# Three weight splits, an output product's banks, the first input chunks and the final store of a two-block transformer kernel are put in another order

### What does this kernel compute?

```python
def first_block(x, ...):                       # 512 tokens, width 1024
    h = rms_norm(x, norm_mix[i])
    z = h @ w_in[i]                            # pool input u, and q, k, v of 8 heads of 64
    y_pool = multiscale_pool(u, w_pool[i], pool_scale[i])
    y_attn = neighbourhood_attention(q, k, v, q_norm[i], k_norm[i], rpb[i])
    x = x + jnp.concatenate([y_pool, y_attn], axis=-1) @ w_out[i]
    x = x + expert_choice_ffn(rms_norm(x, norm_ffn[i]), w_router[i], w_gate[i], w_up[i], w_down[i])
    g = jax.nn.sigmoid(rms_norm(x, norm_ple[i]) @ w_ple_gate[i])
    return x + g * rms_norm(p[i] @ w_ple_proj[i], norm_ple_post[i])

def second_block(x, c, ...):
    x = gmlp_layer(x, c, ...)
    kv_groups = shared_kv(x, c, ...)
    return dilated_layer(x, c, kv_groups, ...)  # ends in x + gate * (y @ w_out)
```

### What was edited?

- The slab copies of ScalarE inside attention stand at the end of items 0, 4, 9 and 13 (before: 1, 5, 9, 13), VectorE's splits of the same slabs in items 1, 5, 10 and 14 (before: 1, 5, 9, 13).
- The pooled and output products take their banks from bank 1 on instead of bank 0, so the first output tile writes bank 5 and not bank 4, which holds the last attention output.
- The first two input chunks are made together, by passes: all high*high products of both (as the high parts of the norm come), then those with the low activations, then those with the low weights. VectorE makes the norm's low parts before the first slab's split, and ScalarE's Silu of the small vector c comes after the norm's high parts.
- The fourth head's sum of squares is made between the halves of the value product, and its root and final scaling stand ahead of the next slab's split.
- The output is stored in five parts: the left column half at once, and the right half by row tiles as each is done.

```diff
--- before.py
+++ after.py
@@ -343,6 +343,9 @@
 
         HEADS1 = (4, 5, 8, 9, 6, 7, 10, 11)
         BEHIND = (6, 7, 10, 11, 0, 1, 2, 3)
+
+
+        COPY_IN, SPLIT_IN = (0, 4, 9, 13), (1, 5, 10, 14)
         ITEMS1 = [(c, t) for c in range(H1 // 2) for t in range(NT)]
         N1 = len(ITEMS1)
 
@@ -351,12 +354,13 @@
             return BEHIND[i // 2] if 0 < i < N1 and i % 2 == 1 else None
 
         for k, j in enumerate(HEADS1[:4]):
-            note(("in", j), "head")
+
+            note(("in", j), "head", 6 if k == 0 else None)
             if k:
                 note(("inss", HEADS1[k - 1]), "act")
+        note(("inss", HEADS1[3]), "act")
         for t in range(NT):
             note(("v", t), "act")
-        note(("inss", HEADS1[3]), "act")
         for i in range(N1 + 1):
             if i in (0, 14):
                 note(("ada", i // 14), "dve", 7)
@@ -374,7 +378,7 @@
                 note(("in", j), "head" if j >= 4 else "act", 5 + i // 2 % 2)
             if i and i % NT == 0:
                 note(("ot1", i // NT - 1), "lo", 4)
-        ring[0] = 0
+        ring[0] = 1
         for g in range(4):
             note(("pool", g), "lo")
         for h in range(2):
@@ -773,9 +777,14 @@
                         sp.wait_ge(freed["dve"], fills[("am", g - 2, 1)][2])
                     sp.dma_start(BS[g % 2][:, :], bc(a["a_b_spatial_2"], g * P, P)).then_inc(s_bs[g % 2], 16)
                 load(n)
-            sp.wait_ge(x_upd, 32)
-            sp.dma_start(out[0].rearrange("(t p) d -> p t d", p=P), X[:, :, :]).then_inc(s_store, 16)
-            sp.wait_ge(s_store, 16)
+
+            rows_out = out[0].rearrange("(t p) d -> p t d", p=P)
+            sp.wait_ge(x_upd, 28)
+            sp.dma_start(rows_out[:, :, 0:512], X[:, :, 0:512]).then_inc(s_store, 16)
+            for t in range(NT):
+                sp.wait_ge(x_upd, 29 + t)
+                sp.dma_start(rows_out[:, t, 512:D], X[:, t, 512:D]).then_inc(s_store, 16)
+            sp.wait_ge(s_store, 16 * (NT + 1))
 
 
         @block.gpsimd
@@ -949,12 +958,42 @@
             pe.wait_ge(s_const, 16)
             pe.wait_ge(s_init, 4)
             norm(0)
-            for k, j in enumerate(HEADS1[:4]):
-                fm_chunk(W_IN[j // 2], j % 2, ("in", j), AH, AL, 0 if k == 0 else None)
-                if k:
-                    head_squares(("inss", HEADS1[k - 1]), k - 1, blocks64)
-            tm_unit(W_V[0], [("v", t) for t in range(NT)], AH, AL)
-            head_squares(("inss", HEADS1[3]), 3, blocks64)
+            def first_chunks():
+
+                w = W_IN[HEADS1[0] // 2]
+                banks = {}
+
+                def products(c, kc, weights, x, start=False, stop=False):
+                    cols = slice(kc * 256 + c * P, kc * 256 + (c + 1) * P)
+                    return mm(banks[c][:, :], weights[:, cols], x[:, kc, :], start=start, stop=stop)
+
+                pe.wait_ge(hi_ready, w + 1)
+                for n in range(KD + 2):
+                    if n < KD:
+                        pe.wait_ge(f_hi, n + 1)
+                    for c, kc in ((0, n), (1, n - 2)):
+                        if kc == 0:
+                            banks[c] = begin(("in", HEADS1[c]), ends_next=False)
+                        if 0 <= kc < KD:
+                            products(c, kc, WHI[w % 2], AH, start=(kc == 0))
+                for kc in range(KD):
+                    pe.wait_ge(f_lo, kc + 1)
+                    for c in range(2):
+                        products(c, kc, WHI[w % 2], AL)
+                pe.wait_ge(lo_ready, w + 1)
+                for c, j in enumerate(HEADS1[:2]):
+                    for kc in range(KD):
+                        last = products(c, kc, WLO[w % 2], AH, stop=(kc == KD - 1))
+                    ends(("in", j))
+                    last.then_inc(filled, 1)
+
+            first_chunks()
+            head_squares(("inss", HEADS1[0]), 0, blocks64)
+            for k, j in enumerate(HEADS1[2:4], 2):
+                fm_chunk(W_IN[j // 2], j % 2, ("in", j), AH, AL)
+                head_squares(("inss", HEADS1[k - 1]), k - 1, blocks64)
+            tm_unit(W_V[0], [("v", t) for t in range(NT)], AH, AL,
+                    between=lambda: head_squares(("inss", HEADS1[3]), 3, blocks64))
 
             def in_step(s):
 
@@ -1487,7 +1526,7 @@
                             sp = SP1[j % 4][:, 0:n]
                             act.wait_ge(freed["dve"], fills[("a1s", i, x)][2])
                             nc.scalar.activation(sp, sp, ACT.Exp, bias=NM[x], scale=-1.0, accum_out=RS[j % 4]).then_inc(a_exp, 1)
-                        if i % 4 == 1:
+                        if i in COPY_IN:
                             split_upto(W_IN[BEHIND[i // 2] // 2] + 1)
 
             tables = nc.scalar.preload_act_table
@@ -1496,19 +1535,21 @@
             act.wait_ge(s_init, 4)
             split_upto(0)
             act.wait_ge(freed["dve"], 1)
-            nc.scalar.activation(CSIL, pcol("c_2", 0, KD), ACT.Silu).then_inc(s_csil, 1)
             norm_hi(0)
             split_upto(1)
+            nc.scalar.activation(CSIL, pcol("c_2", 0, KD), ACT.Silu).then_inc(s_csil, 1)
+            tables(ACT.Sqrt)
             for k, j in enumerate(HEADS1[:4]):
                 if k == 2:
                     split_upto(W_V[0][0])
                 head_square(("in", j), k)
                 if k:
                     head_std(("inss", HEADS1[k - 1]), k - 1, HD1, ("in", HEADS1[k - 3]) if k >= 3 else None)
+            split_upto(W_V[0][1])
+            head_std(("inss", HEADS1[3]), 3, HD1, ("in", HEADS1[1]))
             split_upto(W_V[0][1] + 1)
             for t in range(NT):
                 nc.scalar.copy(V1[:, t, :], take(("v", t))[:, :]).then_inc(freed["act"], 1)
-            head_std(("inss", HEADS1[3]), 3, HD1, ("in", HEADS1[1]))
             nc.scalar.preload_act_table(ACT.Exp)
             attention1()
             ot1_hi(3)
@@ -1904,7 +1945,6 @@
             dve.wait_ge(freed["dve"], 1)
             ts(QG1, pcol("q_norm"), HD1 ** -0.5, None, ALU.mult).then_inc(s_cols, 1)
             ts(QG2, pcol("b_q_norm_g_2"), P ** -0.5, None, ALU.mult).then_inc(s_cols, 1)
-            split_upto(0)
             norm_lo(0)
             split_upto(1)
             dve.wait_ge(s_cols, 2)
@@ -1920,8 +1960,9 @@
                     split_upto(W_V[0][0])
                 if k:
                     in_final(HEADS1[k - 1])
+            split_upto(W_V[0][1])
+            in_final(HEADS1[3])
             split_upto(W_V[0][1] + 1)
-            in_final(HEADS1[3])
 
             dve.wait_ge(s_bias, 16 * 2)
             def ot1_lo(c):
@@ -1961,7 +2002,7 @@
                     in_final(j, 0)
                 if i > 1 and i % NT == 1:
                     ot1_lo(i // NT - 1)
-                if i < N1 and i % 4 == 1:
+                if i in SPLIT_IN:
                     split_upto(W_IN[BEHIND[i // 2] // 2] + 1)
                 if i in (0, 3, 7, 11):
                     fold(len(folded))
```

### What did one profiled run look like?

One profiled execution on the slowest core, in us unless ns is written; L12 is line 12 of the kernel. 1 busy time (PEld: TensorE's weight loads), 2 busy tenths in 40 slices (PEclk: granted clock), 3 DMA queues, 4 the chain that ended last, 5 costly groups with the idle time before them and its releaser, 6 DMA issues.

```text
span 2051.4 us, 22608 instructions
## 1 busy us (share of the span) xinstructions
PE 1920.8 (94%) x9097; PEld 1142.4 (56%) x9097; DVE 841.5 (41%) x1258; ACT 576.0 (28%) x894; POOL 37.1 (2%) x40
## 2 busy tenths in 40 slices
PE   7989899999999899899998998999999999999998
PEld 6656633332333333223323377888888788778786
DVE  5885621111111111111111166466565676876453
ACT  4463510000000000000000055443133434357651
POOL 1023000000000000000000000000000000000000
PEclk9999999999999999999999999999999999999999
DMA  8422399999999999999999954545354222211101
GB/s 264 165 93 99 151 429 427 429 428 428 428 429 429 428 429 428 428 429 429 428 428 429 422 182 146 187 145 187 110 170 155 72 93 82 82 62 42 42 22 41
DMA packets 104534, 528.13 MB, mean 257 GB/s; under 512 B 6935, under 2 KB 52821, under 8 KB 79765
## 3 DMA queue, kind: packets, MB, share of 16 engines
q1 hardware_dynamic: 101844, 520.55, 63.2%
q0 software_dynamic: 1008, 3.52, 0.8%
q10 hardware_dynamic: 1616, 3.15, 0.4%
HBM read 524.97 MB, written 2.23 MB: 257 GB/s over the span
## 4 chain that ended last, share of the span: by engine, by line
PE 68%; DMA 21%; DVE 6%; ACT 4%; issue 1%; ACTq 0%; DVEq 0%
DMA w_expert<-in_w_up 21%; PE bank L1138 11%; PE bank L1127 8%; PE bank L888 5%; PE bank L911 5%; PE bank L889 5%; PE bank L890 5%; PE bank L913 5%; PE bank L912 5%; PE bank L1100 3%; PE bank L930 1%; DVE full L1853 1%; PE bank L1350 1%; DVE w_lo L1788 1%; PE bank L1319 1%
## 5 line engine op out<-in xcount | busy, mean ns | idle before, releaser
L1127 PE MATMUL bank<-w_expert,chosen 128*64 128x512 f32 x2048 | 468.4, 598 | 60.8 <-DMA w_expert<-in_w_up 44.0
L1127 PEld LDWEIGHTS bank<-w_expert,chosen 128*64 128x64 f32 x2048 | 136.8, 136 | 373.6 <-issue 270.7
L2053 DVE TENSOR_TENSOR x_res<-x_res,bank 128x512 f32<-128x512 f32 x136 | 87.2, 684 | 424.0 <-PE bank L1148 403.9
L1788 DVE TENSOR_TENSOR w_lo<-raw,w_hi 128x2048 fp32r<-128x2048 f32 x75 | 171.9, 2292 | 151.6 <-ACT w_hi L1397 151.5
L1138 PE MATMUL bank<-w_expert,hidden_t 128*64 128x512 f32 x1024 | 226.8, 595 | 4.6 <-ACT hidden_t L1581 4.6
L1397 ACT CAST w_hi<-raw 128x2048 fp32r<-128x2048 f32 x75 | 142.9, 1905 | 148.8 <-PE bank L913 132.0
L888 PE MATMUL bank<-act_hi,w_hi 128*128 128x512 f32 x424 | 173.5, 409 | 0.1
L889 PE MATMUL bank<-act_lo,w_hi 128*128 128x512 f32 x424 | 166.1, 392 | 0.0
L890 PE MATMUL bank<-act_hi,w_lo 128*128 128x512 f32 x424 | 166.1, 392 | 0.0
L2075 DVE TENSOR_TENSOR hidden_rows<-gate_silu,bank 128x512 f32<-128x512 f32 x32 | 20.6, 684 | 350.3 <-PE bank L1127 350.3
L1138 PEld LDWEIGHTS bank<-w_expert,hidden_t 128*64 128x64 f32 x1024 | 75.7, 137 | 132.4 <-issue 123.0
(11 more groups left out here) (304 smaller groups left out, 2469.7 us busy)
## 6 DMA issues: line engine op xcount, KB each, us to landing
w_expert<-in_w_gate SPq DMA_DIRECT2D x64, 2048.0 KB, 35.3
w_expert<-in_w_up SPq DMA_DIRECT2D x64, 2048.0 KB, 32.4
w_expert<-in_w_down SPq DMA_DIRECT2D x64, 2048.0 KB, 34.1
raw<-in_a_w_in SPq DMA_DIRECT2D x24, 1024.0 KB, 6.5
raw<-in_b_w_in SPq DMA_DIRECT2D x16, 1024.0 KB, 5.3
raw<-in_a_ada_w SPq DMA_DIRECT2D x12, 1024.0 KB, 5.2
raw<-in_b_ada_w SPq DMA_DIRECT2D x12, 1024.0 KB, 6.5
raw<-in_kv_ada_w SPq DMA_DIRECT2D x8, 1024.0 KB, 5.3
```

What stands on the lines that cost most here:

```text
L1127: last = mm(PS[b0 + n][HALF[x], :], XE[:, k % 4, HALF[k // 4]], WE[place][:, c0:c0 + 512], start=(k == 0), stop=(k == KD - 1), skip_group_ ...
L1788: tt(WLO[w % 2][:, :], RAW[slot(n_of["W"][w])][:, :], WHI[w % 2][:, :].bitcast(F32), ALU.subtract).then_inc(lo_ready, 1)
L2053: tt(part, part, ps[:, :], ALU.add).then_inc(d_add, 1)
```

### How fast was the old version?

| what | before |
|---|---|
| time, median of 3 runs | 2055.8 us (2055.24 to 2059.15) |
| time of the profiled execution | 2053.2 us |
| span of the profile | 2051.4 us |
| PE busy | 1920.8 us (94%) |
| DVE busy | 841.5 us (41%) |
| ACT busy | 576.0 us (28%) |
| chain that ended last, by engine | PE 68%, DMA 21%, DVE 6%, ACT 4% |

### What did the forecast say?

The prediction took TensorE to set the pace until the expert weights stream. Start 1.5, attention 8, output product 2 and store 3.5 summed to 15 us saved, giving 2040.8 us, range 2036 to 2046.

### What happened to the run time?

The kernel now needs 1.0% less time.

The changed kernel takes 2035.07 us (median of 4 executions, 2034.45 to 2039.08) against 2056.44 us of the kernel before in the same comparison: ratio 0.9898, 95% interval 0.9884 to 0.9912, so 18 to 24 us less. Executions of the kernel before spread from 2053.0 to 2060.0 us over the comparisons of this study, and its traced one, 2053.2 us, is among the shortest, while the traced one of the changed kernel, 2035.62 us, is close to its median. So the two spans differ by only 17.6 us (2051.4 to 2033.8), and that is what two traces can account for.

A forecast was written before the change was run, and what follows sets the result against it.

The forecast's parts named there:

- the attention term of the sum: Attention: TensorE's waits for VectorE's probabilities, 11.2 us in nine waits, shrink by 8 us with copy and split in different items.
- The store's term: End of kernel: 7.0 us from the whole store's issue to the end; an eighth should take 3 to 4, 3.5 saved.
- That time saved early reaches the end whole: First 200 us: TensorE sets the pace and gates the expert loads, so time saved there should reach the end whole.
- the low clock only as a danger of the change: Attention: a new wait leaves TensorE at low clock, 192 input products cost 46 us, giving 2087 us; slower 0.02.
- Start, 1.5 us forecast: Input transposes: with table load and weight split behind the norm's pieces, they start near 16.6 instead of 18.1, 1.5 us saved.
- Banks, 2 us forecast: Output product: its first bank no longer waits for the last read of the attention output; 2 of 2.2 us gained.

### Why was the prediction too small?

The time fell by more than was forecast: 2035.07 us where 2040.8 with a range of 2036 to 2046 was given. The main cause, and the largest part of the 21 us, is attention, where TensorE no longer waits for VectorE to split a weight slab: with the two tuples of items moved and nothing else, the kernel took 2046.7 us instead of 2054.4 (interval of the gain 4.7 to 10.5 us), and TensorE's waits for the probabilities fell from 11.2 to 4.1 us. The step that failed is the attention term of the sum, 8 us: it counted TensorE's waits alone and put the stretches of half clock behind them at nothing, where attention became 9.5 us shorter in the two traces compared and 10.8 us on average over eight. The store's term was sized too small as well (3.5 us for 4.6), and a new wait of 0.7 us ahead of attention was counted as nothing.

- **That time saved early reaches the end whole** held. The first gather of the experts came 13.4 us earlier, and 1788 us later the last sum was still 13.0 us earlier. The loads of the expert weights moved along: the first was issued at 182.8 us instead of 195.6.
- **Attention, 8 us forecast, 9.5 us in the traces.** The idea was right: VectorE stood idle for ScalarE's copy and then subtracted for 2.29 us, both ahead of the probabilities that TensorE needed. The timeline of the kernel before shows it at the third such place, with the longest of the waits:

```profile
133.02 1.89 ACT L1397 CAST w_hi<-raw 128x2048 fp32r<-128x2048 f32 x1
...
138.42 0.55 PE L996 MATMUL bank<-const_early,s 128*128 128x128 f32 x3 [2.97 <-DVE s L1939]
```

  With the split an item on, the waits of all nine places fell from 11.2 to 3.9 us, 7.3 us, a little less than the 8 forecast. The rest, 2.2 us, was not in the sum. Most of it is TensorE's clock. The stretch around the end of attention in the kernel before, and then in the changed kernel (stretch; us; busy us and count of PE, PEld, DVE, ACT, POOL; granted clock; DMA share; GB/s):

```profile
154.00:179.00 25.00, 20.39 (x128) 14.53 (x126) 13.78 (x29) 12.77 (x26) 11.03 (x10) 0.93 0.11 24
```

```profile
154.00:179.00 25.00, 23.59 (x130) 17.36 (x130) 12.49 (x22) 10.37 (x19) 12.83 (x10) 1.00 0.14 46
```

  25 us at 0.93 give away 1.75 us; from 69 to 154 us the two traces have the same clock (0.94, then 1.00). These two traces show too little of it. Eight kernels were traced, five with the slabs' copies and splits in the items of the kernel before (old) and three with them in the new items. From the first product ahead of attention to its last group of products with the values, the same work of TensorE in each, they took:

  | kernel | copies and splits | attention, us | waits for the probabilities, us | granted clock |
  |---|---|---|---|---|
  | before | old items | 107.6 | 11.2 | 0.97 |
  | store alone changed | old items | 109.8 | 10.9 | 0.94 |
  | banks alone changed | old items | 110.0 | 11.0 | 0.94 |
  | start alone changed | old items | 112.1 | 11.0 | 0.91 |
  | changed, attention put back | old items | 109.3 | 11.0 | 0.94 |
  | attention alone changed | new items | 100.4 | 4.1 | 0.97 |
  | attention and banks changed | new items | 98.4 | 5.0 | 1.00 |
  | changed | new items | 98.1 | 3.9 | 0.98 |

  That is 109.8 us on average with the old items and 99.0 with the new ones. The waits hardly differ among the first five; the clock does, and the kernel before, whose rows the forecast was added up from, happened to be traced in the execution of the five that lost least to it. With only the two tuples put back in the changed kernel, the waits grew by 7.1 us and attention by 11.3: a wait of TensorE can cost twice, once as a wait and once as products at half clock behind it. The forecast used the low clock only as a danger of the change, and not as something that the waits of the kernel before were already paying for. In its "Part 1" on the clock gate the page "TensorE: Matmul & The Clock Gate" of the Trainium skill says that the throttled state is the default and activity releases it; the table goes with that, as the clock is 0.91 to 0.97 with 11 us of waits in attention and 0.97 to 1.00 with 4 to 5.
- **Store, 3.5 us forecast, 4.6 measured.** That a part of 256 KB, an eighth of the output, takes 3 to 4 us was scaled from a 1 MB load at 5.3 us. The parts landed in 2.0 us, and the end came 2.4 us behind the last sum instead of 7.0. The Trainium skill's page "DMA: Bandwidth & Descriptors" gives in "Anatomy of one DMA — SWDGE (gpsimd) path" a fit of about 2.0 us and 436 GB/s; for 256 KB and 2 MB that is an estimate of 2.6 and 6.8 us, 4.2 us saved. The traces' 2.0 and 6.6 us are close to it, on another kind of queue than the fit was made on.
- **Start, 1.5 us forecast, 1.3 kept.** Moving the table load and the first split behind the norm's pieces brought 2.2 us by the end of the second chunk (the sum of squares there began at 31.9 to 33.2 us in the five traces with the old start and at 30.1 to 30.5 in the three with the new one). 0.9 us went again: with the fourth head's sum of squares moved ahead, TensorE stood 0.72 us for ScalarE's last copy of the values, which that product had covered. The forecast counted nothing there. With this part alone the kernel took 2054.2 us against 2054.4, no difference.
- **Banks, 2 us forecast, 2.3 measured.** The output product followed 0.59 us behind attention and not 2.90.
- **The base.** By the two traces the parts add up to 17.6 us, and from the 2055.8 us that the sum started at that is 2038.2 us, inside the range. The medians differ by 21.4 us. With attention's average of 10.8 us for the 9.5 of the pair the parts make 18.9 us, a time of 2036.9; the last 1.8 us stay open. The kernel before had medians of 2054.4, 2056.4 and 2058.5 us in three comparisons, and its traced execution, 2053.2 us, was below all of them. A sum of rows of one execution was set against a median of three others, and 5 us to either side left little room for that. The granted clock goes with the difference: of 31 executions of the kernel before with a clock on record, the 16 of up to 2054.7 us had 0.9910 on average and the 15 from 2056.7 us on 0.9888, and 0.0022 of 2056 us is 4.5 us, where their mean times lie 4.8 us apart. One such long execution was traced, with the start part alone changed (2061.1 us): its span is 7.9 us longer than that of the kernel before, of which 4.5 are in attention at the clock of 0.91, 2.7 between the output product and the first gather and 2.4 behind it, less 1.7 at the start.

How much each part is worth in company is settled only roughly: with attention's part put back in the changed kernel it took 2045.3 us, 10.2 us above the 2035.07 (from two comparisons, so without an interval; 11.2 us between the spans), against 7.7 us for attention alone.

### What carries over to other kernels?

When one engine prepares data for the next in two steps on two engines, don't place both steps in the same round of a lockstep loop: put the first a round ahead or the second a round on, so that neither stands idle in front of the work that the busiest engine waits for. Removing a short wait of TensorE can be worth more than the wait, if traces show products at half clock behind such waits; look for that in more than one trace of the kernel before and count it, as one execution can come through the same wait at full clock. A store that ends the kernel is worth cutting so that only a small last part is left behind the last result.

### What did the runs show of the hardware?

- The granted clock fell in the middle of dense work, behind waits of 2 to 3 us: with attention alone changed, the output product started six products some 0.24 us apart behind a wait of 2.25 us and then went to 0.43 us, the lower of the two levels (1.2 and 2.4 GHz). With that wait removed too, the clock was 1.00 from 129 to 178 us. Shorter waits did not always keep it up: the changed kernel had a clock of 0.94 from 69 to 100 us, where it waited 0.7 us and did sixteen products of one column. Whether the clock falls behind a given wait differs between executions of the same code. Behind the same wait of 3 us in attention, the kernel before went on at full clock (first block), and the kernel with the store alone changed, which has the same instructions up to the store, at half clock:

```profile
138.42 0.55 PE L996 MATMUL bank<-const_early,s 128*128 128x128 f32 x3 [2.97 <-DVE s L1939]
...
139.04 0.39 PE L966 MATMUL bank<-act_lo,w_hi 128*128 128x512 f32 x1
```

```profile
138.59 0.90 PE L1000 MATMUL bank<-const_early,s 128*128 128x128 f32 x3 [3.00 <-DVE s L1943]
...
139.72 0.63 PE L970 MATMUL bank<-act_lo,w_hi 128*128 128x512 f32 x1
```

  The Trainium skill's page "TensorE: Matmul & The Clock Gate" says in its "Part 1" on the clock gate that the number of slow products at a kernel's start varies from run to run; the same two traces agree, as the products of the first input chunk are 0.43 us apart until 23.9 us in the one and until 21.9 us in the other.
- A 256 KB store landed in 2.0 us and a 2 MB store in 6.6 us, eight times the bytes in 3.3 times the time.
